# Two more pairs of tiles through seven products in the first half of both down projections, their forms summed by GpSimd

### What is the reference?

```python
def swiglu(h, w_gate, w_up, w_down):
    return (jax.nn.silu(h @ w_gate) * (h @ w_up)) @ w_down
...
        x = x + 0.5 * swiglu(rmsnorm(x, norm_ffn1[l]), w1_gate[l], w1_up[l], w1_down[l])
...
        x = x + 0.5 * swiglu(rmsnorm(x, norm_ffn2[l]), w2_gate[l], w2_up[l], w2_down[l])
```

### What was edited?

The first half of each down projection gets eight units instead of six, with one plain chunk beside each of the first seven and two beside the last, and five plain chunks ahead of them instead of four; the second half of the second projection keeps six. The forms are made in four stages instead of three, into a buffer of four stages over the whole `act` region, and their sums (`make_row_forms`) move from VectorE to GpSimd, with the places of their rounding and splitting moved. The raw forms now lie in the region of `xr`, and the four transfers that bring the residual back into `xr` go out together ahead of chunk 22, after the last forms are split, instead of one by one ahead of chunks 6 to 9.

```diff
--- before.py
+++ after.py
@@ -75,14 +75,17 @@
-UNITS = 6
-PAIR_CHUNKS = tuple((0, kc) for kc in range(3, 7)) \
-    + tuple(chunk for i in range(UNITS)
-            for chunk in (("unit", i), *(((0, 2 * i + 7), (0, 2 * i + 8)) if i < 2 else
-                                         ((1, 2 * i - 1), (1, 2 * i)))))
+UNITS, SECOND_UNITS = 8, 6
+PLAIN_FIRST = 5
+BESIDE_UNIT = (1, 1, 1, 1, 1, 1, 1, 2)
+PAIR_ROWS = tuple((0, kc) for kc in range(9, 11)) + tuple((1, kc) for kc in range(4, 11))
+UNIT_CHUNK = tuple(PLAIN_FIRST + i + sum(BESIDE_UNIT[:i]) for i in range(UNITS))
+PAIR_CHUNKS = tuple((0, kc) for kc in range(4, 9)) \
+    + tuple(chunk for i, n in enumerate(BESIDE_UNIT)
+            for chunk in (("unit", i), *PAIR_ROWS[sum(BESIDE_UNIT[:i]):sum(BESIDE_UNIT[:i + 1])]))
 ROW_CHUNKS = tuple((nb, kc) for nb in (2, 3) for kc in range(FT // 4))
 SECOND_CHUNKS = tuple((2, kc) for kc in range(3, 7)) \
-    + tuple(chunk for i in range(UNITS)
+    + tuple(chunk for i in range(SECOND_UNITS)
             for chunk in (("second", i), (2, i + 7) if i < 4 else (3, i - 1))) \
     + tuple((3, kc) for kc in range(5, FT // 4))
...
 UNIT_PARTS = ((0, "F0"), (1, 0), (0, "F1"), (0, "F2"), (1, 1), (0, "F3"))
-PAIR_PARTS = halves_of(range(4)) \
-    + tuple((c + dc, part) for c in range(4, 4 + 3 * UNITS, 3)
-            for dc, part in UNIT_PARTS + ((2, 0), (2, 1)))
+PAIR_PARTS = halves_of(range(PLAIN_FIRST)) \
+    + tuple((c + dc, part) for c, n in zip(UNIT_CHUNK, BESIDE_UNIT)
+            for dc, part in UNIT_PARTS + ((2, 0), (2, 1)) * (n - 1))
 ROW_PARTS = halves_of(range(22, 44))
 SECOND_PARTS = halves_of(range(22, 26)) \
-    + tuple((c + dc, part) for c in range(26, 26 + 2 * UNITS, 2) for dc, part in UNIT_PARTS) \
-    + halves_of(range(26 + 2 * UNITS, 44))
+    + tuple((c + dc, part) for c in range(26, 26 + 2 * SECOND_UNITS, 2) for dc, part in UNIT_PARTS) \
+    + halves_of(range(26 + 2 * SECOND_UNITS, 44))
...
-PAIR_PIECES = 8 + 8 * UNITS
-SECOND_LAST = PAIR_PIECES + 8 + 6 * UNITS
-ROW_FORMS_AT = (5, 20, 36)
-ROW_LAST_H_AT = 16
-ROW_P1_AT = (54, SECOND_LAST - 2)
+PAIR_PIECES = len(PAIR_PARTS)
+SECOND_LAST = PAIR_PIECES + 8 + 6 * SECOND_UNITS
+ROW_FORMS_AT = (10, 19, 31, 43)
+ROW_LAST_H_AT = 14
+ROW_P1_AT = (PAIR_PIECES - 2, SECOND_LAST - 2)
...
-RESTORE_AT = (6, 7, 8, 9)
+RESTORE_AT, RESTORES = 22, 4
...
-        row_forms = at("row_forms", [P, 2, 4, UNITS, P], F32R, act_at + 4 * 2 * S * 4)
-        raw_row_forms = at("raw_row_forms", [P, 4, 2, P], F32, act_at + 2 * 2 * S * 4)
+        row_forms = at("row_forms", [P, 4, 2, 4, 2, P], F32R, act_at)
+        raw_row_forms = at("raw_row_forms", [P, 4, 2, P], F32, fast_at)
...
+        def row_forms_of(stage):
+
+            return row_forms[:, (stage + 1) % 4, :, :, :, :]
...
-                    if c in RESTORE_AT:
-                        if c == RESTORE_AT[0]:
-                            sp.wait_ge(product_ready, f["sb"] + GATE_SBS)
-                        n = RESTORE_AT.index(c)
-                        cols = slice(n * QCOLS, (n + 1) * QCOLS)
-                        sp.dma_start(xr[:, :, cols], (x_saved if f["turn"] else x)[:, cols]
-                                     .rearrange("(t p) n -> p t n", p=P)).then_inc(x_restored, 16)
+                    if c == RESTORE_AT:
+                        sp.wait_ge(product_ready, f["sb"] + GATE_SBS)
+                        sp.wait_ge(row_forms_ready, len(ROW_FORMS_AT) * (net(f) + 1))
+                        for n in range(RESTORES):
+                            held = slice(n * QCOLS, (n + 1) * QCOLS)
+                            sp.dma_start(xr[:, :, held], (x_saved if f["turn"] else x)[:, held]
+                                         .rearrange("(t p) n -> p t n", p=P)).then_inc(x_restored, 16)
...
-                return add_product(bank, row_forms[:, 0, form, i, :], row_forms[:, 1, form, i, :],
-                                   slot, j, first, last)
-
-            def unit_piece(part, i, slot):
-
-                begins, ends = i == 0, i == UNITS - 1
+                hi, lo = (row_forms_of(i // 2)[:, part, form, i % 2, :] for part in range(2))
+                return add_product(bank, hi, lo, slot, j, first, last)
+
+            def unit_piece(part, i, slot, units):
+
+                begins, ends = i == 0, i == units - 1
...
+                k0 = 2 * (UNITS if nb < 2 else SECOND_UNITS)
+                begin = (k0, (FT, k0)[t])[nb % 2] if pair else 0
                 return rows_of(t, p % SPLIT_SLOTS, DOWN_BANKS[nb], h, (k, k + 1), begin,
...
-                act_e.activation(row_forms[:, 0, :, 2 * n:2 * n + 2, :], raw_row_forms[:, :, :, :],
+                act_e.activation(row_forms_of(n)[:, 0, :, :, :], raw_row_forms[:, :, :, :],
...
-                    if p - 2 in ROW_FORMS_AT:
-                        round_row_forms(f, ROW_FORMS_AT.index(p - 2))
+                    if p in ROW_FORMS_AT:
+                        round_row_forms(f, ROW_FORMS_AT.index(p))
...
-            row_form_steps = [0]
-
-            def make_row_forms(f, n):
-
-                def stepped(ins):
-                    row_form_steps[0] += 1
-                    ins.then_inc(row_form_step, 1)
...
-                dve.tensor_tensor(row_forms[:, 1, :, 2 * n:2 * n + 2, :], raw_row_forms[:, :, :, :],
-                                  row_forms[:, 0, :, 2 * n:2 * n + 2, :].bitcast(F32),
+                dve.tensor_tensor(row_forms_of(n)[:, 1, :, :, :], raw_row_forms[:, :, :, :],
+                                  row_forms_of(n)[:, 0, :, :, :].bitcast(F32),
                                   ALU.subtract).then_inc(row_forms_ready, 1)
...
-                    if p in ROW_FORMS_AT:
-                        make_row_forms(f, ROW_FORMS_AT.index(p))
-                    if p - 3 in ROW_FORMS_AT:
-                        split_row_forms(f, ROW_FORMS_AT.index(p - 3))
+                    if p - 1 in ROW_FORMS_AT:
+                        split_row_forms(f, ROW_FORMS_AT.index(p - 1))
                     if p == ROW_LAST_H_AT + 1:
                         split_h(sb - 1, FT - SB, last_turned)
...
+            def make_row_forms(f, n):
+
+                def stepped(ins):
+                    row_form_steps[0] += 1
+                    ins.then_inc(row_form_step, 1)
+                    pool.wait_ge(row_form_step, row_form_steps[0])
+
+                done = len(ROW_FORMS_AT) * net(f) + n
+                tiles = slice(4 * n, 4 * n + 4)
+                pool.wait_ge(h_ready, f["sb"] + n + 1)
+                pool.wait_ge(row_forms_ready, done)
+                if n == 0:
+                    pool.wait_ge(h_squared, f["sb"] + GATE_SBS)
+                    pool.wait_ge(piece_used, f["first"] + GATE_PIECES)
+                whole = gu[:, :, :].rearrange("p a (b n) -> p (a b) n", n=S)
+                pool.tensor_tensor(whole, h[:, tiles, 0:S].bitcast(F32),
+                                  h[:, tiles, S:2 * S].bitcast(F32),
+                                  ALU.add).then_inc(row_whole_ready, 1)
+                pool.wait_ge(row_whole_ready, done + 1)
+                pairs = gu[:, :, :].rearrange("p i (k t n) -> p i k t n", k=2, t=2)
+                a11, a21 = (pairs[:, :, 0, t, :] for t in range(2))
+                a12, a22 = (pairs[:, :, 1, t, :] for t in range(2))
+                s5, s7, s2, s12 = (raw_row_forms[:, m, :, :] for m in range(4))
+                stepped(pool.tensor_tensor(s5, a21, a22, ALU.subtract))
+                stepped(pool.tensor_tensor(s2, a11, s5, ALU.subtract))
+                stepped(pool.tensor_tensor(s7, a21, a11, ALU.subtract))
+                pool.tensor_tensor(s12, a12, s2, ALU.subtract).then_inc(raw_row_forms_ready, 1)
...
+                for n in range(len(ROW_FORMS_AT)):
+                    make_row_forms(f, n)
```

More of the change, by code:

```diff
@@ L830, in down_rows @@
                 k, pair = 4 * kc + 2 * half, nb < 2 or net(f) == 1
-                begin = (12, (FT, 12)[t])[nb % 2] if pair else 0
+                k0 = 2 * (UNITS if nb < 2 else SECOND_UNITS)
+                begin = (k0, (FT, k0)[t])[nb % 2] if pair else 0
                 return rows_of(t, p % SPLIT_SLOTS, DOWN_BANKS[nb], h, (k, k + 1), begin,
@@ L854, in down @@
                     if is_unit(nb):
-                        unit_piece(part, kc, p % SPLIT_SLOTS).then_inc(piece_used, 1)
+                        unit_piece(part, kc, p % SPLIT_SLOTS,
+                                   UNITS if nb == "unit" else SECOND_UNITS).then_inc(piece_used, 1)
                     elif f["turn"] == 0 or p < count - TAIL_PIECES:
@@ L1192, in round_row_forms @@
                 act_e.wait_ge(raw_row_forms_ready, len(ROW_FORMS_AT) * net(f) + n + 1)
-                act_e.activation(row_forms[:, 0, :, 2 * n:2 * n + 2, :], raw_row_forms[:, :, :, :],
+                act_e.activation(row_forms_of(n)[:, 0, :, :, :], raw_row_forms[:, :, :, :],
                                  ACT.Copy).then_inc(row_forms_hi_ready, 1)
             def copy_row_p1(f, first, second):
```

(7 more changed lines are left out.)

### What does the profiler show before the change?

How to read it: one execution, slowest core, us unless ns; L and a number is a source line. 1 busy time by engine, 2 the same in 40 slices (tenths; PEclk the granted TensorE clock), 3 DMA queues, 4 the chain that set the end, 5 groups by cost and what they waited for, 6 DMA issues and landing times.

```text
span 1685.8 us, 21945 instructions
## 1 busy us (share of the span) xinstructions
PE 1674.9 (99%) x7500; PEld 1389.3 (82%) x7500; DVE 1457.2 (86%) x1753; ACT 921.7 (55%) x1094; POOL 233.6 (14%) x397
## 2 busy tenths in 40 slices
PE   9999999999999999999999999999999999999998
PEld 7788888888888888888888888888888888888886
DVE  7999999999988787587977889999999999888896
ACT  6655555555555544454555545555555555555554
POOL 0222222222220000000040002222222222200000
PEclk9999999999999999999999999999999999999999
DMA  7677777777775655666544575777777777765564
GB/s 277 205 230 232 230 225 224 224 224 225 223 266 195 250 199 196 208 202 199 175 149 153 189 256 169 226 230 224 229 227 232 215 244 225 249 237 190 184 200 174
DMA packets 189502, 362.96 MB, mean 215 GB/s; under 512 B 12233, under 2 KB 24449, under 8 KB 189057
## 3 DMA queue, kind: packets, MB, share of 16 engines
q1 hardware_dynamic: 170528, 336.70, 59.3%
q0 software_dynamic: 16976, 24.14, 6.5%
q10 hardware_dynamic: 1936, 1.32, 0.3%
HBM read 346.39 MB, written 4.19 MB: 208 GB/s over the span
## 4 chain that ended last, share of the span: by engine, by line
PE 98%; DVE 1%; ACT 0%; issue 0%; DMA 0%; SPq 0%; ACTq 0%; DVEq 0%
PE banks L636 23%; PE banks L634 23%; PE banks L635 23%; PE banks L727 7%; PE banks L728 7%; PE banks L729 7%; PE banks L620 2%; PE banks L653 1%; PE banks L623 1%; PE banks L874 0%; PE banks L898 0%; DMA raw<-in_w_gate 0%; PE banks L886 0%; DVE w_lo L1373 0%; ACT gu L1051 0%
## 5 line engine op out<-in xcount | busy, mean ns | idle before, releaser
L1149 ACT ACTIVATE w_hi<-raw 128x1024 fp32r<-128x1024 f32 (+1 forms) x440 | 425.4, 997 | 288.9 <-PE banks L636 185.1
L1597 DVE TENSOR_TENSOR w_lo<-raw,w_hi 128x1024 fp32r<-128x1024 f32 (+1 forms) x440 | 491.4, 1144 | 52.6 <-ACT w_hi L1149 52.6
L634 PE MATMUL banks<-w_hi,act 128*128 128x512 f32 x1056 | 411.6, 390 | 0.0
L636 PE MATMUL banks<-w_lo,act 128*128 128x512 f32 x1056 | 410.9, 389 | 0.0
L635 PE MATMUL banks<-w_hi,act 128*128 128x512 f32 x1056 | 410.8, 389 | 0.0
L1187 ACT ACTIVATE w_hi<-raw 128x1024 fp32r<-128x1024 f32 x212 | 214.5, 1022 | 216.8 <-PE banks L636 170.9
L1692 DVE TENSOR_TENSOR w_lo<-raw,w_hi 128x1024 fp32r<-128x1024 f32 x212 | 246.5, 1177 | 75.6 <-ACT w_hi L1187 72.8
L634 PE MATMUL banks<-w_hi,h 128*128 128x512 f32 x688 | 267.8, 389 | 0.0
L636 PE MATMUL banks<-w_lo,h 128*128 128x512 f32 x688 | 267.7, 389 | 0.0
L635 PE MATMUL banks<-w_hi,h 128*128 128x512 f32 x688 | 267.6, 389 | 0.0
L2122 POOL DMA_DIRECT2D turned<-squared x320 | 170.9, 557 | 681.5 <-DVE squared L1448 675.7
(11 more groups left out here) (201 smaller groups left out, 1741.0 us busy)
## 6 DMA issues: line engine op xcount, KB each, us to landing
raw<-in_w_down SPq DMA_DIRECT2D x88, 1024.0 KB, 6.2
raw<-in_w_gate SPq DMA_DIRECT2D x84, 1024.0 KB, 5.2
raw<-in_w_up SPq DMA_DIRECT2D x84, 1024.0 KB, 5.4
raw<-in_w_in SPq DMA_DIRECT2D x32, 1024.0 KB, 5.4
raw<-in_w_out SPq DMA_DIRECT2D x16, 1024.0 KB, 5.0
turned<-squared POOLq DMA_DIRECT2D x320, 32.0 KB, 1.8
raw<-in_w_up POOLq DMA_DIRECT2D x20, 512.0 KB, 7.0
raw<-in_w_up SPq DMA_DIRECT2D x8, 512.0 KB, 9.4
```

The lines of the kernel that those rows point to most:

```text
L634: pe.matmul(dst, operand[:, k, hi], w_hi[:, s, w], start=k == first, stop=False)
L636: mm = pe.matmul(dst, operand[:, k, hi], w_lo[:, s, w], start=False, stop=k == last)
L1149: act_e.activation(fast_split(w_hi, p, shift), fast_raw(name, shift), ACT.Copy).then_inc(hi_ready, 1)
L1597: dve.tensor_tensor(fast_split(w_lo, p, shift), fast_raw(ORDER[p], shift), fast_split(w_hi, p, shift).bitcast(F32), ALU.subtract).then_inc ...
```

### How fast was the old version?

| what | before |
| --- | --- |
| time, median of 3 runs (lowest to highest) | 1687.75 us (1687.64 to 1688.31) |
| the profiled execution: its time, its span | 1687.65 us, 1685.8 us |
| TensorE matmuls: busy, share, number | 1674.9 us, 99%, 7500 |
| VectorE: busy, share | 1457.2 us, 86% |
| ScalarE: busy, share | 921.7 us, 55% |
| GpSimd: busy, share | 233.6 us, 14% |
| chain that ended last | TensorE 98%, VectorE 1% |
| splits of the down weights on VectorE, 128x1024 | 194, mean 1222 ns |
| VectorE's add of 1024 columns for the forms | 6, mean 1217 ns |
| VectorE's sums of 256 columns for the forms | 24, mean 426 ns |
| VectorE's split of the forms | 6, mean 1218 ns |

### Did it help?

The kernel now needs 1.5% more time.

The changed kernel takes 1714.75 us (median of 3 runs, 1712.21 to 1714.77) against 1687.75: 27.0 us more, a ratio of 1.0154 with a 95% interval of 1.0131 to 1.0177. Its profiled execution took 1712.21 us, with a span of 1710.4 us.

The account below looks back on a forecast made before the run. TensorE was taken to bound the kernel where the change acts; waits for VectorE of some 5 us per projection, 10 in all, less 2.7 saved, end it 7 us later, at 1695 us, 8 in 10 between 1686 and 1701.

Parts of the forecast that it names:

- the sum of what TensorE waits for VectorE: Down projections: VectorE's extra 15 us against 6 us free and a lead of about 4; TensorE waits some 5 us each.
- the first stage of forms: First half of each down projection: it falls among plain pieces and is absorbed; only the other three fall among units.
- a stage of GpSimd's sums: Among the units: 1024 + 4 x 256 columns cost VectorE 3 us, as much as its own sums cost.
- the free time: VectorE beside a unit and one plain chunk: busy 9.32 of 10.20 us, about 0.9 free; seven pairs, 6 us.
- 12 matmuls at 0.227 us: TensorE, two units added to each of the two down projections: 12 matmuls go, 2.7 us saved if nothing else waits.
- 0.8 us per 512 columns: VectorE splits beside GpSimd's tensor_tensor: 2.00 us instead of 1.21 beside 508 columns, so about 0.8 us per 512.
- five splits of 1.2 us: VectorE among the seven pairs: four splits of forms, 1.2 us each, and one of the last h tiles, about the same.
- the lead of four split slots: VectorE's lead in each projection, about 4 us, set against its extra work together with the free time.

### Why was the prediction right in direction and wrong in size?

The forecast was slower, 1695 us (1686 to 1701); measured were 1714.75 us, 27.0 over the kernel before, outside the range. The step that failed is the sum of what TensorE waits for VectorE, 5 us per projection: the first stage of forms, called absorbed and put at nothing, cost 8.9 us; a stage of GpSimd's sums, put at 3 us of VectorE, cost 3.9; the free time, put at 0.9 us a unit, was 0.52; and a fall of TensorE's clock was not in it.

The main cause is as forecast: sums of forms laid into a stretch in which VectorE, which splits the weights for TensorE, has no time left, so that TensorE waits for the splits. With the sums of one stage on VectorE ahead of the units and those of the other three cut to 2 columns, the kernel took 1686.94 us, 1.0 less than the kernel before; with these three whole on GpSimd, 1706.04; with the first stage there too, as in the change, 1714.75. So of 27.0 us the three stages among the units make 19.1, the first stage 8.9, and the eight units by themselves -1.0.

- Saved: 12 matmuls at 0.227 us, 2.7 us. Right by the count; when the sums were nearly gone, 1.0 of it was seen.
- Each stage of GpSimd's sums would cost VectorE 3 us: too little. The same four groups of VectorE's work (four splits and two sums of weight blocks) took 10.18 us beside a stage and 6.26 without, 3.9 us. The estimate took 0.8 us per 512 columns from splits that began 0.11 and 0.24 us after the sums they met; over 2048 columns that is 3.2, rounded down.
- VectorE would have 0.9 us free per unit: too much. In the kernel before it was busy 9.32 us of the 10.20 of a unit and a plain chunk, but its timeline there names only one idle time, 0.52 us; the rest are gaps of 0.03 to 0.04 us between instructions. Seven pairs of a unit and a plain chunk give 3.6 us, not 6.

```profile
1609.97 2.60 DVE L1692 TENSOR_TENSOR w_lo<-raw,w_hi 128x1024 fp32r<-128x1024 f32 x2 [0.52 <-ACT w_hi L1187]
```

- The first stage would fall among plain pieces and be absorbed: wrong. Its work on VectorE was, its time was not. GpSimd had 16 transfers to issue first (8.56 us) and needed 8.1 us for five sums, ScalarE waited 4.18 us for them with the weights behind, and VectorE entered the units without its lead. That is 8.9 us in all, part of it the clock; the steps from ScalarE's wait to TensorE's are read from the timelines, the 8.9 us from the two kernels with and without this stage on GpSimd.
- The clock was not in the sum at all. After a gap of 2.88 us between two matmuls the granted clock stood at 0.50 (1.2 GHz) for about 3.5 us. Windows of 2 us show three such falls in the two stretches; 2 us times what the clock lacks of 1.00, added up, is 6.8 us of full-speed time, not all of it on top of the waits. With the first stage's sums put on VectorE it is 1.7 us, so up to 5.1 of the 8.9 us of the first stage can be the clock; no run separates the two. It is not the main cause: with all sums on VectorE the clock stayed at 1.00 in both stretches, and the kernel still took 13.4 us more.

The forecast fell 20 us short. By these numbers 8.9 of it are the first stage, 6 x 0.9 = 5.4 the cost of the other stages, and 2 x (6 - 3.6) = 4.8 the free time.

Set right, an estimate per projection: five splits of 1.2 us and three stages of 3.9 are 17.7 us. Less 3.6 free and a lead of about 4, TensorE waits 10.1, twice 20.2, less 2.7 saved: 17.5, where 18.1 was measured with the first stage on VectorE. The same sum with VectorE's own 2.9 us a stage gives 6 + 8.7 - 7.6 = 7.1, twice 14.2, less 2.7: 11.5, where 13.4 was measured. With hardly any sums it gives no wait and 2.7 us saved, where 1.0 was. The sum is made after the event and comes within 2 us each time; the lead of four split slots, which it keeps at 4 us, was not measured by itself.

That two engines slow each other here agrees with the Trainium skill, SBUF — State Buffer, "Who interferes with whom": a VectorE instruction with two SBUF inputs contends with a GpSimd instruction that reads SBUF, for a shared pair of ports that the page calls "an exclusive lock". The trace agrees: GpSimd's add of 1024 columns ran from 500.32 to 503.57 us, and a VectorE sum of 0.69 us that began at 501.35 took 2.77 and ended 0.55 us after the add, longer by 2.1 us. GPSIMD Engine Reference of the Trainium skill, section 4.1, would leave elementwise work with two inputs to VectorE, as GpSimd is about twice as slow; here an add of 1024 columns took VectorE 1.22 us and GpSimd 2.42 where it began beside an idle VectorE, and one that VectorE's sum ran into held it up for about 2.1.

### What carries over to other kernels?

Work moved from a full engine to a free one relieves nothing if the free one takes turns with the full one: price it by how much longer the full engine's instructions get beside it, over the whole instruction, and only then compare with doing it there. Count as free only idle time that a timeline names, not span less busy time, and ask of each moved result when its new engine can begin, since an engine that waits in program order passes a late result on to everything behind it. A reduced product that saves three matmuls, 0.7 us, per unit has to bring its operands for less than that on the engine that feeds TensorE, where that engine has no time to spare. Whether other places for the sums of forms would hide them was not tried.

### What did the runs show of the hardware that was not expected?

GpSimd's instructions carry their wait in their duration. With the sums cut to 2 columns, the same add of 8 elements per partition took 0.20 us when it began while VectorE stood idle, and 1.06 beside a VectorE split; VectorE's sums beside these small instructions stayed at 0.69 us. GpSimd's timeline, and the VectorE split that follows the short add:

```profile
496.96 0.20 POOL L2143 TENSOR_TENSOR gu<-h 128x8 f32<-128x8 f32 x1 [9.33 <-DVE row_forms L1741]
...
515.81 1.06 POOL L2143 TENSOR_TENSOR gu<-h 128x8 f32<-128x8 f32 x1 [15.31 <-DVE row_forms L1741]
...
497.15 1.23 DVE L1701 TENSOR_TENSOR w_lo<-raw,w_hi 128x1024 fp32r<-128x1024 f32 x1 [0.35 <-ACT w_hi L1196]
```

Of the full add of 1024 columns the same can be read: 2.42 us at 487.65, with VectorE idle at its start, and 3.25 at 500.32, with a VectorE split running until 501.32.
